# One ScalarE table for exponential and logarithm, loaded by the program itself in an attention, convolution and expert-retrieval layer

### Which function is being tuned?

```python
xn = rms_norm(x, g_mix)
q, k, v, c, gt = jnp.split(xn @ w_in, SPLITS, axis=-1)
q = rms_norm(q.reshape(B, T, N_HEADS, 2, HEAD_DIM), g_qn)      # k alike
p = jax.nn.softmax(s, axis=-1); a = p[:, :, 0] - lam * p[:, :, 1]
o = rms_norm(a @ v, g_sub) * (1.0 - lambda_init)               # per head
u = c_a * jax.nn.sigmoid(c_gate); y = depthwise_conv(u, 31 taps)
y = jax.nn.silu(layer_norm(y, g_cln, b_cln)) @ w_conv_out
h = x + (sigmoid(ga) * (o @ w_attn_out) + sigmoid(gc) * y) @ w_out
# PEER: for each token and each of 8 heads, the best 16 of 128 x 128 experts
g = jax.nn.softmax(best_s, axis=-1)
act = jax.nn.gelu(jnp.einsum('thkd,td->thk', expert_u[idx], xt))
y = h + jnp.einsum('thk,thkd->td', g * act, expert_v[idx])
```

### What does the change do?

`exp_and_log()` issues one explicit load of the table set `natural_log_exp_and_others`, which holds both functions, if `table[0]` doesn't name it already. It is called after the waits and straight ahead of the logarithm in `root` and `rows` and of the exponentials in `attend_streams`, `attend_prompt` and `search`. `own_table(name)` notes ahead of sigmoid, silu and gelu that another table will be in place; their loads stay the compiler's. TensorE gets one wait in `gates`.

```diff
         @front.part
         def gates(g, j, part):
+            if j == 0 and part == 0 and g == LIVE:
+                pe.wait_ge(s_done, 16)
             by_channel(block_number(g, MERGE + 2 * j), g, part, xn[g])
...
+        table = [None]
+
+        def exp_and_log():
+
+            if table[0] != "natural_log_exp_and_others":
+                table[0] = "natural_log_exp_and_others"
+                nc.scalar.preload_act_table_set(table[0])
+
+        def own_table(name):
+            table[0] = name
+
...
             act.wait_ge(aux_ps, a + 1)
             if r >= 2:
                 act.wait_ge(rz_used, r - 1)
+            exp_and_log()
             nc.scalar.activation(rz[r % 2][:, 0:n], aux(a)[:, 0:n], ACT.Ln, scale=scale, bias=eps).then_inc(aux_read, 1)
...
                 act.wait_ge(blk_dve, emptied(n - 2))
+            own_table("sigmoid")
...
                 if k >= 4:
                     act.wait_ge(s_pT, k - 3)
+                exp_and_log()
                 nc.scalar.activation(sp_probs[k % 4], s_lg[k % 2], ACT.Exp, bias=s_nmx[k % 2], scale=SCALE, accum_out=s_den[k % 2]).then_inc(s_exp, 1)
...
                 if k >= 2:
                     act.wait_ge(p_pT, base + k - 1)
+                exp_and_log()
                 for j in range(2):
...
                 act.wait_ge(y_norm, DT * g + j + 1)
+                own_table("silu")
...
                 act.wait_ge(blk_dve, emptied(n - 3))
+            own_table("sigmoid")
...
                 if n >= 1:
                     act.wait_ge(x2_ready, n)
+                exp_and_log()
                 nc.scalar.activation(hstd, ss, ACT.Ln, scale=1.0 / D, bias=eps).then_inc(r_ln, 1)
...
                 act.wait_ge(best_ready, n + 1)
+                exp_and_log()
                 nc.scalar.activation(ex, bs, ACT.Exp, bias=nb, accum_out=esum).then_inc(exp_ready, 1)
...
                 if k >= 2:
                     act.wait_ge(diag_ready, k - 1)
+                own_table("gelu")
```

### What did one profiled run look like?

How to read it: one execution, slowest core, us unless ns; L and a number is a source line. 1 busy time by engine, 2 the same in 40 slices (tenths; PEclk the granted TensorE clock), 3 DMA queues, 4 the chain that set the end, 5 groups by cost and what they waited for, 6 DMA issues and landing times.

```text
span 2801.8 us, 29730 instructions
## 1 busy us (share of the span) xinstructions
PE 1841.6 (66%) x10660; PEld 1240.7 (44%) x10660; DVE 1490.8 (53%) x4068; ACT 796.4 (28%) x1633; POOL 723.2 (26%) x650
## 2 busy tenths in 40 slices
PE   8998796557897956589757677586766533333333
PEld 7875585335675623266535565354554200000000
DVE  1854101444665648555534366565525677657764
ACT  1444401013344524542111256424411110000100
POOL 0000000213332312333213133223312444434441
PEclk9995898778998976799878789766887755655656
DMA  4330244868997786779988899989799999999997
GB/s 159 104 121 15 75 158 157 312 244 328 409 391 280 306 297 269 319 309 421 420 339 325 291 420 375 366 327 373 313 377 386 421 421 420 420 374 421 421 422 299
DMA packets 133890, 882.73 MB, mean 315 GB/s; under 512 B 15728, under 2 KB 22256, under 8 KB 31344
## 3 DMA queue, kind: packets, MB, share of 16 engines
q0 software_dynamic: 92880, 673.75, 59.4%
q1 hardware_dynamic: 24448, 171.37, 16.0%
q10 hardware_dynamic: 16416, 35.72, 3.9%
HBM read 860.80 MB, written 19.98 MB: 314 GB/s over the span
## 4 chain that ended last, share of the span: by engine, by line
PE 41%; DMA 33%; DVE 9%; ACT 8%; issue 6%; POOL 2%; ACTq 0%; SPq 0%; DVEq 0%; POOLq 0%
DMA uv<-in_exp_uv,idx 22%; PE psum L572 17%; PE psum L832 8%; PE psum L852 6%; DMA xs<-hx 4%; PE psum L586 3%; DVE uv L1456 2%; DMA srch<-scs 2%; POOL uv L546 2%; DMA scs<-work 2%; ACT L883 1%; ACT work L1130 1%; PE psum L695 1%; DMA w<-in_caches 1%; ACT L1109 1%
## 5 line engine op out<-in xcount | busy, mean ns | idle before, releaser
L546 POOL DMA_INDIRECT uv<-in_exp_uv,idx x488 | 544.5, 1116 | 1719.9 <-PE psum L832 1066.5
L1456 DVE CUSTOM_DVE_ANT_0 uv<-uv,xs 128x1024 f32<-128x1024 f32 x488 | 590.5, 1222 | 383.0 <-DMA uv<-in_exp_uv,idx 280.7
L832 PE MATMUL psum<-uv,wst 128*32 128x512 f32 x1952 | 413.3, 841 | 402.6 <-DVE wst L1438 359.6
L572 PE MATMUL psum<-xn,w 128*128 128x256 f32 (+1 forms) x3072 | 605.6, 357 | 46.8 <-DVE kT L1190 18.9
L572 PEld LDWEIGHTS psum<-xn,w 128*128 128x128 f32 x3072 | 524.0, 199 | 151.2 <-issue 88.0
L832 PEld LDWEIGHTS psum<-uv,wst 128*32 128x32 f32 x1952 | 73.6, 136 | 611.3 <-DVE wst L1438 430.0
L1109 ACT ACTIVATE small<-small 128x4 f32<-128x4 f32 x160 | 32.8, 205 | 849.1 <-DVE small L1456 843.0
L832 PE MATMUL psum<-v,wst 128*32 128x512 f32 x296 | 139.0, 862 | 43.8 <-DVE wst L1438 43.8
L546 POOL DMA_INDIRECT v<-in_exp_uv,idx x74 | 89.6, 1211 | 201.1 <-PE psum L832 183.4
L1130 ACT ACTIVATE work<-consts,cols 128x128 f32<-128x128 f32 x464 | 138.0, 392 | 0.8 <-PE psum L852 0.8
L852 PE MATMUL psum<-u,work 128*128 128x256 f32 x544 | 127.0, 391 | 12.3 <-issue 12.3
(11 more groups left out here) (180 smaller groups left out, 2546.5 us busy)
## 6 DMA issues: line engine op xcount, KB each, us to landing
w<-in_wts SPq DMA_DIRECT2D x144, 1024.0 KB, 9.4
xs<-hx ACTq DMA_DIRECT2D x20, 512.0 KB, 12.2
w<-in_caches SPq DMA_DIRECT2D x8, 1024.0 KB, 8.9
uv<-in_exp_uv,idx POOLq DMA_INDIRECT x488, 17.0
srch<-scs ACTq DMA_DIRECT2D x40, 128.0 KB, 7.7
scs<-work ACTq DMA_DIRECT2D x16, 256.0 KB, 9.1
u<-in_keys SPq DMA_DIRECT2D x3, 1024.0 KB, 9.4
hx<-y ACTq DMA_DIRECT2D x5, 512.0 KB, 9.1
```

The costliest lines, as they stand in the source:

```text
L546: nc.gpsimd.indirect_dma_start(out=uv[SLOT[m]], out_offset=None, in_=exp_uv, in_offset=bass.IndirectOffsetOnAxis(ap=idx[k % IDX_RING][:, 4 ...
L572: last = nc.tensor.matmul(bank(n)[:, part * T:(part + 1) * T], wslot[position(n) % W_RING][:, k, part * P:(part + 1) * P], rows_of[:, k, : ...
L832: last = nc.tensor.matmul(psum[32 * j:32 * j + 32, s, :], wst[k % 2][:, j, :], uv[SLOT[item_of(4 * k + j)]][:, D + s * 512:D + (s + 1) * 512],
L1456: nc.vector.tensor_tensor_reduce(row, row, xs[:, j, :], 1.0, 0.0, ALU.mult, ALU.add, a_dot[k % 2][:, j:j + 1]).then_inc(dots, 1)
```

### How long did it take before?

| | us |
|---|---|
| three runs | 2800.86, 2807.79, 2810.40 |
| median | 2807.79 |
| the profiled execution, its own time | 2804.04 |
| span of its profile | 2801.8 |
| ScalarE (ACT) busy | 796.4 (28%) |
| TensorE (PE) busy | 1841.6 (66%) |
| DVE busy | 1490.8 (53%) |

### What happened to the run time?

The kernel now needs 2.2% less time.

The changed kernel takes 2743.57 us (median of four runs, 2738.30 to 2749.51) against 2806.28 us for the kernel before (median of four, 2800.86 to 2810.40): a ratio of 0.9780, 95% interval 0.9763 to 0.9798. The forecast was 2745, range 2724 to 2777. The profiled execution took 2744.88 us, with a span of 2742.6; the one before had 2801.8.

The account below looks back on a forecast made before the run. ScalarE, 8% of the chain (TensorE 41%, DMA 33%), was taken to bound only certain stages. Terms 27.6 + 3.9 + 15 + 2.6 + 3.9 + 15 - 9 = 59 us off 2804.0 gave 2745, range 2724 to 2777.

Parts of the forecast that it names:

- `onorm`, group 0, 20.1: Head norm of group 0: both loads of 8 heads go, a head takes 1.31 instead of 3.82 us; 20.1 us off.
- `lnsq`, 2.6 each: Layer norm root: two loads go, 2.6 us off in groups 0 and 1; group 2's counted under a joint cap.
- `rows`, 3.9: `rows` of groups 0 and 1: three loads of 1.30 us go in each, 3.9 us off per group.
- `norm`, 1 in all: `norm`, three groups: exponential's load goes, logarithm's load now behind the wait; between 0 and 3.9 us, taken as 1.
- Roots of the qk stage, 0: Groups 1 and 2: 13 of 16 roots swap a hidden load for one behind the wait; ready as before, 0 us.
- `values`, group 2, 3.9: Two roots without gelu between them: four loads go, the search's load moves behind its wait; 3.9 us off.
- `onorm`, group 1, 15: Head norm of group 1: DVE becomes late, floor 17.1 of 36 us; between 10 and 18.9 us, taken as 15.
- `onorm` and `lnsq`, group 2, 15: Both norms of group 2: ScalarE's part shrinks, gain capped by 16.6 us of idle DMA time; 15 us off.
- Losses, -9: Loads now behind waits cost 5 us in attention of group 1, 2 in that of group 2, 2 in search.
- The wait on TensorE, 0: In `gates`: the copy it waits for ends before the gates block begins, so the added wait costs 0 us.
- the transfers take it back: Rival, chance 0.17: gains in groups 1 and 2 are lost at the next gather; 27.6 us remains, 2776 us.
- The loads that came out of cover decide: Rival, chance 0.03, slower: 49 loads ahead of exponentials in search and attention lie on the path, 64 us.

Follow-up runs that it names:

- the repeat: The changed kernel run again with no edit, beside the kernel before: 2742.03 us, ratio 0.9777.

### Why was the prediction right?

The mechanism held: two loads of each root left ScalarE where ScalarE was late, the time came off there, and with the loads put back it returned. That the total, 59 us, came out to the microsecond is partly luck: single terms missed by up to about 4 us, on both sides.

- **`onorm`, group 0, 20.1: 19.0.** The cycle is 1.27 us where 1.31 was forecast, with TensorE as the releaser. What is missing went at the start and the end of the stage. 16 loads are worth 19.0 / 16 = 1.19 each, so the choice of 1.30 with no drain was right. The 42 us estimated from the Trainium skill, ScalarE: Activation LUTs, section "What ACT_TABLE_LOAD costs", did not come; the runs disagree with the drain, also where the loads were put back (3.82 us a head with two of them).
- **`lnsq`, 2.6 each: 0.9, 0.9, 1.5.** This step was wrong. In group 0, before (first fence), the load ahead of the logarithm ran from 304.11 to 305.39 while TensorE's last sums ran until 304.96. So only 0.43 of it was exposed, and with the load between logarithm and exponential 1.73 were to be won. Then the same 16 matmuls took 7.16 us instead of 6.36, and the root now waits 0.91 for them (second fence). 1.73 - 0.80 = 0.93, which is what was measured. Why they were slower stands in the last section. In group 2 the step gained 0.2 at the logarithm and 1.3 at the exponential.

```profile
298.49 6.36 PE L756 MATMUL psum<-sq,consts 128*128 128x256 f32 x16 [6.20 <-ACT sq L875]
304.68 0.28 PE L757 MATMUL psum<-consts 128*128 128x1 f32 x2
...
304.11 1.28 ACT L883 ACT_TABLE_LOAD   x1
305.90 1.28 ACT L885 ACT_TABLE_LOAD   x1
```

```profile
279.07 7.16 PE L756 MATMUL psum<-sq,consts 128*128 128x256 f32 x16 [1.41 <-ACT sq L888]
...
286.39 0.47 ACT L897 ACTIVATE rz<-psum,cols 128x256 f32<-128x256 f32 x1 [0.91 <-PE psum L757]
```

- **`rows`, 3.9: 3.8 in both groups,** measured at the step itself (from its first square to its last exponential). The 3.2 and 3.7 of the table are of longer stretches. **`norm`, 1 in all:** at the step 0.4, 0.4 and 0.2; with its load ahead of the wait it is 1.28 each time, which shows what the place took back.
- **Roots of the qk stage, 0.** In group 1 the whole stage gained 0.4. In group 2 the 0.9 of the table holds the 3.9 of `values`, so from the root of `norm` to the last gelu ahead of `values` 3.8 us were lost, and 2.9 in the repeat. That is within what two profiles differ by, but with the roots' loads ahead the same stretch shows a gain of 1.2. What the term hid came out by experiment: the position of the load alone is worth 13 to 15 us, since a load ahead of the wait is free *and* the exponential's is gone. The prediction said that the cover is idle time and the end doesn't move; it should have said that the change gives away there what it could have won.
- **`values`, group 2, 3.9: 3.9.** The gain stands at 38.4 us at the gelu ahead of the search's exponential and at 42.2 at the last root; in the repeat at 43.6 and 47.5. Four loads are gone between these roots, and the search's now stands behind its wait:

```profile
1736.66 1.28 ACT L872 ACT_TABLE_LOAD   x1 [4.15 <-DVE srch L1418]
...
1738.26 0.45 ACT L897 ACTIVATE rz<-psum,cols 128x256 f32<-128x256 f32 x1
1738.74 0.42 ACT L899 ACTIVATE rz<-rz 128x256 f32<-128x256 f32 x1
```

  Where that load was doubled the step gained 2.6, one load less. The term and its mechanism were right.
- **`onorm`, group 1, 15: 13.3,** between the bounds 10 and 18.9, and 15.8 with `lnsq` when put back, where 17.6 was forecast for the two. The prediction named DVE's busy time as the floor; the chain of waits of the changed kernel shows that it was neither DVE nor ScalarE alone.

```profile
1139.85 1.22 PE psum L600 x2
1141.08 3.57 PE psum L834 x16
1144.65 0.85 PE psum L600 x2
...
1147.15 1.23 DVE uv L1478
```

  The experts' 16 matmuls and a dot product, put between two heads by the order, are now waited for, as a load of 1283 ns was before. With the loads in place each of these had been hidden. The 16 matmuls also ran at the lower clock: they took 3.64 us at 1141.01, where 16 of the same line took 1.92 at 1122.98.
- **`onorm` and `lnsq`, group 2, 15: 13.3 + 1.5 = 14.8,** and 15.9 when put back. The reason given was the cap of 16.6 us of idle DMA time, and of those 2.2 were left in the stretch shown. The gain being at the cap fits; no run tested the cap by itself.
- **Losses, -9: -1.9 in the attention of group 1 (5 forecast), -0.6 in that of group 2 (2), and the search not to be read.** The direction is right, the sizes too large by 1 to 3 us. On the chain of the changed kernel's attention of group 1 two explicit loads stand, at 1062.94 and 1077.51 with 1.28 each, so they are not among its larger rows. With the attentions' loads taken ahead about 2 us came back, with the search's 1, neither clear of chance.
- **The tail, unchanged: -1.5,** within what two profiles differ.
- **Beside the terms** the gates of group 0 and the stages from the gates to the last scores of group 2 gave 1.4 and 4.4 that no term had. The 4.4 holds 2.6 at `rows` of group 2, which had been taken for 0 because the queue behind it is full; in the repeat the stretch gave 5.2. They made good what `onorm` and `lnsq` fell short by.
- **The wait on TensorE, 0.** From the last copy of the attention to the end of lnsum it is 10.2 us before (1922.9 to 1933.1) and 10.4 after (1881.3 to 1891.7), and TensorE's L572 again starts well behind that copy:

```profile
1881.12 0.22 ACT L984 ACTIVATE qo<-psum 128x64 f32<-128x64 f32 x1 [5.07 <-PE psum L669]
...
1885.79 3.84 PE L572 MATMUL psum<-xn,w 128*128 128x128 f32 x32
```

  A kernel without this wait wasn't tried.

Of the rivals, "the transfers take it back" is ruled out by the two kernels with loads put back, whose 16 us each reached the end. "The loads that came out of cover decide" had a true core: loads behind waits do cost, but 14.5 us in all and not 64, and not where it looked for them (attention and search), but at the roots, which the prediction had taken for an even exchange.

The rule that a logarithm followed by an exponential takes one load (the Trainium skill, ScalarE: Activation LUTs, section "Table sets: the hidden batching unit") did not hold for the kernel before, with 54 and 54 loads. It holds for the changed one: the 54 exponentials of `root` have no load of their own, as the rows of the qk stage show. The program had to name the table.

### What carries over to other kernels?

A table load's price lies between two ends: none where its engine was idle anyway, and near its full 1.28 us where the engine was late (1.19 each in `onorm` of group 0, about 1 each where loads were put back). So count not the loads but the stages in which this engine ends last, and expect the next engine's own work, hidden so far, to take back a tenth or more of what goes.

When a load is taken over from the compiler, its place comes with it. Written straight ahead of the activation it stands behind that activation's waits; written ahead of them, the same 71 loads gave another 14.5 us here (2727.6 us, ratio 0.9716). And a function that is replaced to save loads has to be paid by an engine that has time for it: 127 loads fewer took 85 us off ScalarE and put 83 on DVE, and the kernel became 13 us slower.

### What was not expected of the hardware?

TensorE's sums of `lnsq` in group 0 ran slower after the change, though nothing about them was edited: 7.16 us against 6.36 for the same 16 matmuls. The stretches of these matmuls, of the kernel before and then of the changed one:

```profile
279.00:298.00 19.00, 4.89 (x8) 2.01 (x8) 2.42 (x5) 18.71 (x26) 0.00 (x0) 0.50 0.00 0
298.50:302.20 3.70, 3.70 (x9) 2.30 (x10) 0.05 (x1) 1.40 (x4) 0.00 (x0) 0.50 0.00 0
302.30:304.70 2.40, 2.26 (x10) 1.21 (x9) 0.00 (x0) 1.84 (x4) 0.00 (x0) 1.00 0.00 0
```

```profile
272.00:279.00 7.00, 5.25 (x10) 2.00 (x8) 2.76 (x6) 5.94 (x17) 0.00 (x0) 0.50 0.00 0
279.10:284.80 5.70, 5.70 (x13) 3.41 (x13) 0.04 (x1) 2.21 (x6) 0.00 (x0) 0.50 0.00 1
284.90:286.00 1.10, 1.03 (x5) 0.60 (x5) 0.00 (x0) 0.42 (x1) 0.00 (x0) 1.00 0.00 0
```

In both kernels the clock had fallen to its lower level (0.50, 1.2 GHz) in `onorm`, where TensorE was busy 4.89 of 19 us before and 5.25 of 7 us after. It came back to 1.00 (2.4 GHz) some 3.7 us into the matmuls of `lnsq` before, and 5.8 us into them after, so more of them ran at the lower level. The same holds in group 1, where they took 6.12 us before and 6.88 after. The sum of one head took 0.70 us at the upper level (at 269.43, clock 1.00) and 1.22 at the lower. The 1.22 that the forecast of `onorm` rests on is thus that of the lower level, and TensorE closed the loop there because of it: in group 1, at 1.00, three heads followed each other every 1.1 us (from 1146.66 on) without a wait for the sum. So the gain of a stage need not scale with the work that was removed. Why the clock came back when it did, no run here was made to tell.
